# Four buffers for the expert activations, and their low part moved in front of the row additions

## The edit

`a_hi` and `a_lo` have four slots, indexed by the tile's place in its quad, in place of two. ScalarE's `high` waits for a product two tiles older than before. VectorE's `low` comes before the first row addition of its tile in place of after it.

```diff
-        a_hi = sb("a_hi", [P, 2, Ta], F32R)[:, :, 0:Td]
-        a_lo = sb("a_lo", [P, 2, Ta], F32R)[:, :, 0:Td]
+        a_hi = sb("a_hi", [P, QUAD, Ta], F32R)[:, :, 0:Td]
+        a_lo = sb("a_lo", [P, QUAD, Ta], F32R)[:, :, 0:Td]
...
-                            pe.matmul(out, vh, a_hi[:, s], start=(begin and i == 0), stop=False)
-                            pe.matmul(out, vh, a_lo[:, s], start=False, stop=False)
-                            last = pe.matmul(out, vl, a_hi[:, s], start=False, stop=(end and i == QUAD - 1))
+                            pe.matmul(out, vh, a_hi[:, i], start=(begin and i == 0), stop=False)
+                            pe.matmul(out, vh, a_lo[:, i], start=False, stop=False)
+                            last = pe.matmul(out, vl, a_hi[:, i], start=False, stop=(end and i == QUAD - 1))
...
                     act.wait_ge(gated, c + (QUAD + 2))
-                    act.wait_ge(t.tile_done, c + (t.tiles + 1))
-                    act.activation(a_hi[:, i % 2], act_f[:, i % A], ACT.Copy).then_inc(ahi_done, 1)
+                    act.wait_ge(t.tile_done, c + (t.tiles - 1))
+                    act.activation(a_hi[:, i % QUAD], act_f[:, i % A], ACT.Copy).then_inc(ahi_done, 1)
...
                     dve.wait_ge(ahi_done, c + 1)
-                    dve.tensor_tensor(a_lo[:, x % 2], act_f[:, x], a_hi[:, x % 2].bitcast(F32),
+                    dve.tensor_tensor(a_lo[:, x % QUAD], act_f[:, x], a_hi[:, x % QUAD].bitcast(F32),
                                       ALU.subtract).then_inc(alo_done, 1)
...
                             t.lo(dve, c + 1, (i + 1) % RAW, (i + 1) % SPLIT)
-                        add_row(q, adds[0])
                         if nxt:
                             low(c + 1, (i + 1) % A)
-                        for j in adds[1:]:
+                        for j in adds:
                             add_row(q, j)
```

## What the kernel has to compute

```python
def experts(args):
    hh, ii, gg = args
    pre = jnp.einsum('ced,cd->ce', jnp.take(u_tab, ii, axis=0), hh)
    act = jax.nn.gelu(pre.astype(jnp.float32), approximate=False).astype(hh.dtype)
    return jnp.einsum('ce,ced->cd', act * gg, jnp.take(v_tab, ii, axis=0))
```

## Where the time went without the edit

| | us |
|---|---|
| time, median of 3 (lowest to highest) | 3984.05 (3983.85 to 3984.91) |
| profiled execution, its own time | 3985.04 |
| its span in the trace | 3983.3 |
| TensorE busy in the span | 3695.1 (93%) |
| VectorE busy | 3179.5 (80%) |
| ScalarE busy | 2007.1 (50%) |
| first to last dense matmul (L1440) of layer 0's and layer 1's expert stages together | starts between 1397.6 and 3954.1 |
| VectorE row addition, L1538, one | 1.278 |

### One profiled run, no edit

How to read it: one execution, slowest core, us unless ns; L and a number is a source line. 1 busy time by engine, 2 the same in 40 slices (tenths; PEclk the granted TensorE clock), 3 DMA queues, 4 the chain that set the end, 5 groups by cost and what they waited for, 6 DMA issues and landing times. The chain is left out here.

```text
span 3983.3 us, 62295 instructions
## 1 busy us (share of the span) xinstructions
PE 3695.1 (93%) x20734; PEld 3225.4 (81%) x20734; DVE 3179.5 (80%) x5860; ACT 2007.1 (50%) x3715; POOL 1215.7 (31%) x969
## 2 busy tenths in 40 slices
PE   7997988999999899999998999788899999899998
PEld 4886867888888778888886777567899999899997
DVE  4997889997876588888885777758988776788887
ACT  3123235888888622222225455433488888333333
POOL 1332213333333244444432222123133222233331
PEclk9998999999999999999999999889899999999999
DMA  5441137999999899999981222221689999999996
GB/s 218 164 155 67 53 96 244 339 350 353 348 346 345 304 408 385 385 386 387 381 343 59 91 80 92 68 85 64 205 305 336 344 357 337 356 372 374 374 373 234
DMA packets 422426, 1052.08 MB, mean 264 GB/s; under 512 B 37200, under 2 KB 181584, under 8 KB 417232
## 3 DMA queue, kind: packets, MB, share of 16 engines
q1 hardware_dynamic: 260944, 539.81, 38.8%
q0 software_dynamic: 119808, 436.26, 29.3%
q10 hardware_dynamic: 41472, 73.42, 5.0%
HBM read 933.97 MB, written 115.34 MB: 263 GB/s over the span
## 5 line engine op out<-in xcount | busy, mean ns | idle before, releaser
L143 ACT ACTIVATE w_hi<-w_raw 128x1024 fp32r<-128x1024 f32 x536 | 568.1, 1060 | 1154.4 <-PE psum L1442 827.4
L175 PE MATMUL psum<-h_hi,w_hi 128*128 128x512 f32 (+1 forms) x2208 | 857.0, 388 | 100.6 <-PEq L758 33.1
L176 PE MATMUL psum<-h_lo,w_hi 128*128 128x512 f32 (+1 forms) x2208 | 826.6, 374 | 0.0
L177 PE MATMUL psum<-h_hi,w_lo 128*128 128x512 f32 (+1 forms) x2208 | 824.0, 373 | 0.0
L154 DVE TENSOR_TENSOR w_lo<-w_raw,w_hi 128x1024 fp32r<-128x1024 f32 x424 | 519.3, 1225 | 337.3 <-ACT w_hi L143 314.3
L1440 PE MATMUL psum<-a_hie,w_hi 128*128 128x512 f32 (+1 forms) x2048 | 738.4, 361 | 44.6 <-DVE a_loe L1529 44.6
L1286 POOL DMA_INDIRECT u_rowsg<-in_peer_u_rows,expert_idx x416 | 453.9, 1091 | 1002.7 <-DVE u_rowsg L1017 872.8
L1441 PE MATMUL psum<-a_loe,w_hi 128*128 128x512 f32 (+1 forms) x2048 | 731.1, 357 | 0.0
L1442 PE MATMUL psum<-a_hie,w_lo 128*128 128x512 f32 (+1 forms) x2048 | 730.8, 357 | 0.0
L1421 POOL DMA_INDIRECT v_rowse<-in_peer_v,expert_idx x416 | 458.7, 1103 | 745.5 <-DVE row_sume L1538 732.6
L154 POOL TENSOR_TENSOR w_lo<-w_raw,w_hi 128x1024 fp32r<-128x1024 f32 x116 | 295.2, 2545 | 915.6 <-ACT w_hi L143 915.6
(11 more groups left out here) (287 smaller groups left out, 5513.1 us busy)
## 6 DMA issues: line engine op xcount, KB each, us to landing
w_raw<-in_peer_u SPq DMA_DIRECT2D x256, 512.0 KB, 5.6
w_raw<-in_peer_v SPq DMA_DIRECT2D x256, 512.0 KB, 6.0
gates<-stageg SPq DMA_DIRECT2D x108, 512.0 KB, 10.1
acts<-act_gg ACTq DMA_DIRECT2D x128, 256.0 KB, 5.5
gte<-gates SPq DMA_DIRECT2D x32, 1024.0 KB, 8.2
act_fe<-acts SPq DMA_DIRECT2D x128, 256.0 KB, 7.8
ada_rows<-in_ada_rows SPq DMA_DIRECT2D x48, 512.0 KB, 3.7
acts<-act_gg ACTq DMA_DIRECT2D x128, 176.0 KB, 5.3
```

What stands on the lines that cost most here:

```text
L143: act.activation(self.weights(s)[0], self.raw[:, slot, :], ACT.Copy).then_inc(self.hi_done, 1)
L175: pe.matmul(out, wh, hi[:, k], start=(k == 0), stop=False)
L176: pe.matmul(out, wh, lo[:, k], start=False, stop=False)
L177: last = pe.matmul(out, wl, hi[:, k], start=False, stop=(k == KC - 1))
```

## On the chip

The kernel now needs 0.72% less time.

| | before | after |
|---|---|---|
| time, median of 4 runs each, us | 3984.48 (3983.85 to 3984.91) | 3954.80 (3953.27 to 3959.45) |
| ratio, 95% interval | | 0.9928 (0.9912 to 0.9943) |
| profiled execution, its own time, us | 3985.04 | 3953.27 |
| its span, us | 3983.3 | 3951.5 |
| layer 1's expert stage, first dense matmul to first update of `xT` from PSUM, us | 3425.43 to 3954.76 = 529.33 | 3423.62 to 3923.00 = 499.38 |

The kernel is 29.7 us faster by the medians, and layer 1's expert stage alone is 29.95 us shorter. Layer 0's stage keeps its length. The profiled executions differ by 1.8 us more than layer 1's stage. This difference was there ahead of all that the change touches: at layer 0's first dense matmul the two were already 2.0 us apart (1397.56 and 1395.57 us).

What follows compares the result with a forecast made beforehand. The prediction took layer 1 to be held back by TensorE's waits for the activations' low part, in every second tile. Removing them gave 3984 - 34 = 3950 us; with 2 us for a residue, 3952 us, range 3945 to 3969 us.

Steps and rivals of the forecast that it cites:

- 64 such losses, 34 us: Layer 1's expert stage: every second tile loses 0.53 us to TensorE's wait for the low part and refilling; 34 us go.
- The four slots and the older wait do nothing: Layer 1: ScalarE's preceding weight rounding has already waited for the product that frees the old slot, so these gain nothing.
- Layer 0 gains nothing: Layer 0's expert stage: TensorE is busy all of 200 us, so there is no wait to shorten.
- the tile with two additions delays the next low part by about 0.6 us, and there is room for that: Layer 1, VectorE: its work is 3.57 us a tile against 3.86 us, so it keeps up despite the 0.6 us delay.
- a residue: Allowance of 2 us added to the summed 3950 us, making the forecast 3952 us.
- The transfers as a brake: Layer 1 needs 398 GB/s; getting only 386, tiles take about 3.98 us and the time is about 3965 us.
- The way to a slower time: Layer 1: later row additions delay gathers, VectorE waits about 0.1 us per tile, ending near 3995 us; chance of slower 0.04.

## Looking back

### Why the prediction was nearly right, and which step of it missed

**The main cause is the move of one subtraction.** The prediction said that in layer 1 every second tile lost 0.53 us, because TensorE waited for the activations' low part, which had to follow a 1.28 us row addition, and that 64 such losses, 34 us, would go. Successive weight roundings of ScalarE follow the ends of tiles; of their 125 distances in layer 1, 62 were 4.34 to 4.44 us before the change, together 33.1 us above 3.85 us a tile. Moving the subtraction in front of the row addition, with nothing else changed, gave 3954.3 us against 3984.77 us, and the long tiles were gone. The full change gave 3954.8 us.

Why only every second tile was long can be read from the rows before. A weight rounding starts when TensorE ends a tile (3703.57 and 3707.43 us), and the low part of the tile after next ends 3.95 us later each time, at 3707.52 us and, by this row, at 3711.38 us:

```profile
3710.86 0.52 DVE L1529 TENSOR_TENSOR a_loe<-act_fe,a_hie 128x352 fp32r<-128x352 f32 x1
```

3.95 us is more than the 3.86 us of an undisturbed tile, so TensorE had to wait; it is less than the 4.39 us that the tile with the wait took, so the low part behind it came in time.

**The matmuls' wait row shows only half of the loss.** TensorE's idle time in that wait was 0.26 us each, 14.9 us between 3480 and 3940 us, but a tile with the wait is 0.53 us longer. Matmuls start 0.16 us apart and last 0.32 us, and idle time counts only from the end of the one before; at the wait the next two starts came after 0.58 and 0.27 us in place of 0.16 us each, 0.53 us late in all. The pauses of the weight loads show about the whole, 30.4 us in 55 places, but without the name of what ended them. The prediction took the loss from the distances of the tiles; this term was sized rightly.

**The four slots and the older wait do nothing.** The prediction said so from the order of ScalarE's program: the weight rounding that stands in front of each activation rounding has already waited for the product that frees the old slot. With the slots and the older wait but the subtraction left behind the addition the kernel took 3984.61 us, ratio 0.9999 (0.9989 to 1.0008).

**Layer 0 gains nothing.** There TensorE was busy all the time; the stage took 698.85 us before and 698.96 us after.

**The step that missed: "the tile with two additions delays the next low part by about 0.6 us, and there is room for that", with 2 us allowed for a residue.** There was not quite room. After the change nearly every fourth tile is still 0.10 to 0.17 us longer than the others, and the distances keep 4.6 us above 3.85 us a tile. The prediction moved the subtraction, and overlooked what it had stood between: it had kept apart the two additions into the same accumulator. Side by side, the second starts 1.43 us after the first in place of 1.20 us; the next low part is late by that, and TensorE's weight load starts 0.17 us late. With the two additions sent to different accumulators all tiles took 3.84 us but one of 3.9 us, and the stage was 493.83 us long, 5.55 us less than with the change and 35.5 us less than before. Of the 4.6 us some 0.6 have a second cause: two such tiles took 4.27 and 4.32 us in place of 3.94 to 4.01, and ahead of both VectorE had waited over 0.8 us for an activation load. So the gain forecast, 34 us less 2, came out as 29.7 us, and the time 2.8 us above the 3952 us forecast.

**The transfers as a brake.** The prediction feared that layer 1 might get only 386 GB/s. It got 395 in the stretch read, and with only half of each weight tile loaded, a sixth of the bytes (329 GB/s), the time stayed at 3954.49 us. Loads do arrive later (weights 5.9 us from issue to landing before, 7.1 us after), and the multiplication by the gates waited for an activation load 12 times, 5.0 us in all. Nearly all of that was covered: with the loads cut these waits and the two tiles over 4.2 us went, and the stage became only 0.3 us shorter. With the additions in different accumulators 6 such waits of up to 0.7 us lengthened no tile. Whether late loads make the wider spread of the changed kernel's runs (3953.27 to 3959.45 us, against 3983.85 to 3984.91 us) was not tried. A spread of this size can also come from ahead of layer 1: in a run of 3956.55 us with the move alone the stage took 498.87 us, less than the 499.38 us in the full change's run of 3953.27 us, but its first dense matmul came at 3427.41 us, against 3423.62 us.

**The way to a slower time**, row buffers freed later and gathers late, did not come: VectorE waits for no gathered row in layer 1.

### What to carry to other kernels

Where TensorE's pauses are short and regular, price them by the distance of successive tiles (here the releases of ScalarE's weight rounding), not by the idle time in the matmuls' wait row, which showed half. When an operation on an in-order engine produces what the bottleneck needs next, put it in front of work that nobody waits for; as here, more buffers bring nothing while an earlier wait in the same program order already covers the slot. Before taking an operation out from between two others, look whether it hid a dependency between them.

### What was not expected of the hardware

Two successive VectorE additions of 128x1024 into the same accumulator, the second waiting on a semaphore for the first, start 1.43 us apart; into different accumulators they start 1.20 us apart, as an operation that need not wait starts about 0.09 us before the one ahead of it has ended. So the dependency costs 0.23 us, although the wait row shows 0.16 us. The Trainium skill, "VectorE: DVE Perf Modes", section "The DRAIN you can't avoid", has eight copies take the same time with a semaphore after each as with one after the last, and concludes that the semaphore costs nothing extra there. No run here has such copies; for these two additions a wait for the neighbour does cost time, and the measurement decides.

Layer 1's stage moved 394 to 398 GB/s in stretches of 50 and 100 us after the change, and up to 404 with the additions in different accumulators. Before the change the DMA engines' mean busy share was already 0.99 at 372 GB/s. A share near 1 was no sign of an exhausted transfer rate here.
